# FFN units of an eleven-layer block kernel: high-weight products of four banks first, low-weight products last

### What does this kernel compute?

```python
def swiglu_ffn(x, w_gu, w_down):
    gate, up = jnp.split(x @ w_gu, 2, axis=-1)
    return (jax.nn.silu(gate) * up) @ w_down
...
h = swiglu_ffn(rms_norm(x, g[0]), ffn_w_gu[layer, 0], ffn_w_down[layer, 0])
...
h = swiglu_ffn(rms_norm(x, g[4]), ffn_w_gu[layer, 1], ffn_w_down[layer, 1])
```

### What was edited?

The products of a unit are issued in another order. All 32 wide products of its four banks come first; each panel's pair of banks now waits for the panel's high part (`hi_made`) and for its banks. Then come all 32 half-wide products, after a wait for the low part (`lo_made`) of each panel, and each bank's last half-wide product closes it and signals `tensor_done`. In the first unit the turn of unit 0's results (`between`) comes after the wide products of the gate panel. Number and size of the products are unchanged, and so is what ScalarE, VectorE and the DMA queues do, and in what order.

```diff
-        def pe_wide(pe, b, slot, m):
-
-            def product(k, low):
-                w = slice(k * PW + m * P, k * PW + m * P + P)
-                if low:
-                    return pe.matmul(bank[b][:, 0:T], w_lo[:, slot, w], act_hi[:, k, :], start=False, stop=False)
-                return pe.matmul(bank[b][:, :], w_hi[:, slot, w], act_both[:, k, :], start=k == 0, stop=k == KT - 1)
-            for k in range(KT - 1):
-                product(k, False)
+        def pe_wide_high(pe, b, slot, m):
+
+            for k in range(KT):
+                w = slice(k * PW + m * P, k * PW + m * P + P)
+                pe.matmul(bank[b][:, :], w_hi[:, slot, w], act_both[:, k, :], start=k == 0, stop=False)
+
+        def pe_wide_low(pe, b, slot, m):
+
             for k in range(KT):
-                product(k, True)
-            return product(KT - 1, False)
+                w = slice(k * PW + m * P, k * PW + m * P + P)
+                last = pe.matmul(bank[b][:, 0:T], w_lo[:, slot, w], act_hi[:, k, :], start=False, stop=k == KT - 1)
+            return last
...
             def pair(p, off, u0, i, between=None):
 
                 for j in range(2):
+                    pe.wait_ge(hi_made, p + (j + 1))
+                    for m in range(2):
+                        r = r0 + 2 + 4 * u0 + 2 * j + m
+                        pe.wait_ge(evacuated[r % BANKS], 2 * i + r // BANKS)
+                        pe_wide_high(pe, r % BANKS, (p0 + off + j) % RING, m)
+                    if j == 0 and between:
+                        between()
+                for j in range(2):
                     pe.wait_ge(lo_made, p + (j + 1))
                     for m in range(2):
                         r = r0 + 2 + 4 * u0 + 2 * j + m
-                        pe.wait_ge(evacuated[r % BANKS], 2 * i + r // BANKS)
-                        pe_wide(pe, r % BANKS, (p0 + off + j) % RING, m).then_inc(tensor_done, 1)
-                    if j == 0 and between:
-                        between()
+                        pe_wide_low(pe, r % BANKS, (p0 + off + j) % RING, m).then_inc(tensor_done, 1)
```

### Where does the old version spend its time?

The page is one execution under the profiler, slowest core; times in us unless marked ns, Lnnn a source line. Parts: engine busy times, 40 slices in busy tenths (PEclk is TensorE's granted clock), DMA queues, the critical chain, the costliest instruction groups (busy, mean ns, idle before and its releaser), DMA issues.

```text
span 2655.3 us, 45241 instructions
## 1 busy us (share of the span) xinstructions
PE 2617.9 (99%) x18380; PEld 2330.2 (88%) x18380; DVE 1802.4 (68%) x2201; ACT 1418.5 (53%) x1882; POOL 142.5 (5%) x229
## 2 busy tenths in 40 slices
PE   9999999999999999999999999999999999999999
PEld 8899989788898888889988888889988888889887
DVE  6676788766657666679757666666566676666765
ACT  6555567544555455458435455453445454455544
POOL 4000000100000000001210000000100000000000
PEclk9999999999999999999999999999999999999999
DMA  7187899655545555544215556555456555554553
GB/s 219 45 282 252 276 323 352 210 190 180 175 139 191 190 175 199 190 142 144 98 34 192 190 175 209 190 180 192 139 172 205 190 183 190 190 167 143 185 190 124
DMA packets 366196, 491.82 MB, mean 185 GB/s; under 512 B 12337, under 2 KB 321169, under 8 KB 366033
## 3 DMA queue, kind: packets, MB, share of 16 engines
q1 hardware_dynamic: 363008, 480.37, 54.6%
q0 software_dynamic: 2576, 7.97, 1.0%
q10 hardware_dynamic: 448, 1.12, 0.1%
HBM read 488.38 MB, written 1.05 MB: 184 GB/s over the span
## 4 chain that ended last, share of the span: by engine, by line
PE 91%; DVE 4%; ACT 3%; issue 1%; POOL 1%; DMA 0%; ACTq 0%; DVEq 0%; POOLq 0%
PE bank_all L368 22%; PE bank_all L367 11%; PE bank_all L347 8%; PE bank_all L349 8%; PE bank_all L348 8%; PE acc_all L347 8%; PE acc_all L349 8%; PE acc_all L348 8%; DVE w_lo L2062 1%; PE acc_all L3371 1%; PE bank_all L3379 1%; ACT w_hi L1947 1%; DVE w_lo L317 1%; PE bank_all L1846 0%; PE bank_all L1847 0%
## 5 line engine op out<-in xcount | busy, mean ns | idle before, releaser
L317 DVE TENSOR_TENSOR w_lo<-raw,w_hi 128x2048 fp32r<-128x2048 f32 x348 | 797.2, 2294 | 391.0 <-ACT w_hi L312 390.9
L312 ACT ACTIVATE w_hi<-raw 128x2048 fp32r<-128x2048 f32 x349 | 667.4, 1915 | 279.7 <-PE acc_all L349 222.5
L368 PE MATMUL bank_all<-act_both,w_hi 128*128 128x512 f32 x2560 | 654.8, 392 | 1.5 <-DVE w_lo L317 1.5
L368 PEld LDWEIGHTS bank_all<-act_both,w_hi 128*128 128x128 f32 x2560 | 465.2, 189 | 84.8 <-DVE w_lo L317 2.0
L367 PEld LDWEIGHTS bank_all<-act_both,w_lo 128*128 128x128 f32 x2560 | 349.2, 190 | 25.1
L347 PE MATMUL acc_all<-w_hi,mix_hi 128*128 128x512 f32 x920 | 360.9, 392 | 2.1 <-DVE mix_lo L3887 1.0
L349 PE MATMUL acc_all<-w_hi,mix_lo 128*128 128x512 f32 x920 | 358.5, 390 | 0.0
L348 PE MATMUL acc_all<-w_lo,mix_hi 128*128 128x512 f32 x920 | 358.1, 389 | 0.0
L367 PE MATMUL bank_all<-act_both,w_lo 128*128 128x256 f32 x2560 | 357.0, 282 | 0.0
L992 ACT ACTIVATE scratch<-bank_all 128x256 f32<-128x256 f32 x320 | 122.1, 385 | 426.4 <-PE bank_all L368 420.0
L347 PE MATMUL bank_all<-act_both,w_hi 128*128 128x256 f32 x1016 | 291.1, 286 | 5.7 <-DVEq L2201 2.1
(11 more groups left out here) (602 smaller groups left out, 3729.5 us busy)
## 6 DMA issues: line engine op xcount, KB each, us to landing
raw<-in_ffn_w_gu SPq DMA_DIRECT2D x176, 1024.0 KB, 5.1
raw<-in_ffn_w_down SPq DMA_DIRECT2D x88, 1024.0 KB, 5.0
raw<-in_ml_w_in SPq DMA_DIRECT2D x24, 1024.0 KB, 5.3
raw<-in_rt_w_in SPq DMA_DIRECT2D x24, 1024.0 KB, 5.1
raw<-in_w_up SPq DMA_DIRECT2D x20, 1024.0 KB, 6.5
raw<-in_w_down SPq DMA_DIRECT2D x19, 1024.0 KB, 5.6
raw<-in_w_gate SPq DMA_DIRECT2D x18, 1024.0 KB, 6.9
moe_raw<-in_w_gate SPq DMA_DIRECT2D x14, 1024.0 KB, 7.0
```

The source lines that it names most:

```text
L312: act.activation(w_hi[0:rows, slot, 0:size], raw[0:rows, slot, 0:size], ACT.Copy).then_inc(hi_made, 1)
L317: dve.tensor_tensor(w_lo[0:rows, slot, 0:size], raw[0:rows, slot, 0:size], w_hi[0:rows, slot, 0:size].bitcast(F32), ALU.subtract).then_inc ...
L368: return pe.matmul(bank[b][:, :], w_hi[:, slot, w], act_both[:, k, :], start=k == 0, stop=k == KT - 1)
```

### How long did it take before?

| | |
|---|---|
| measured time | 2659.18 us |
| profiled execution: time, span | 2657.14 us, 2655.3 us |
| TensorE (PE) busy | 2617.9 us, 99% |
| VectorE (DVE) busy | 1802.4 us, 68% |
| ScalarE (ACT) busy | 1418.5 us, 53% |
| wide products (L368), 2560 of them | 654.8 us busy |
| half-wide products (L367), 2560 of them | 357.0 us busy |
| granted TensorE clock, mean | 0.998 of full |

### What happened to the run time?

Slower: a run takes 1.2% more time than it did.

The changed kernel takes 2690.89 us (median of 4 runs, 2689.96 to 2694.16) where the kernel before takes 2659.48 us (4 runs, 2659.01 to 2659.80). The ratio is 1.0119, 95% interval 1.0107 to 1.0131: slower by 1.2%, 31.4 us. The profiled execution took 2691.8 us, its span is 2690.0 us, and the mean granted TensorE clock is 0.992 (0.998 before). TensorE's busy time rose from 2617.9 to 2629.4 us with the same 18380 products.

A forecast was written before the change was run, and what follows sets the result against it. The prediction took TensorE, 99% busy, to bound the kernel. It added 23.2 us of waits at FFN ends to 2659.2 us and took off 1.5 us, giving 2681 us; it predicted 2680 us, range 2673 to 2685.

The forecast's parts named there:

- the middle of an FFN: Inside an FFN, later bank closings delay silu, casts and slot refills by a few us, but other products cover that: no cost.
- The wait at the ends: At each FFN's last unit, hidden values come after 5.8 us in place of 2.9: TensorE stands 2.9 us, 23 us in all.
- the products behind the wait: After each FFN end, all that follows (norm, turn, next mixer) was to move with the wait; no further cost was summed.
- the first FFN's wait: In the first FFN, a wide product's one wait for a low part, 1.5 us, was to go.
- The changes of width: Three fewer width and bank changes in each of 80 units, about 0.03 us each, give back 7 us; faster by over 0.2%: 5%.

### Why the direction and the wait were forecast rightly, and the time came out above the range

**The main cause.** The new order closes the second gate bank of a unit 1.9 us before the unit's last product ends; before the change it closed 5.6 us before. The split of a further panel waits on ScalarE for the second gate bank (its slot), VectorE's half of that split follows, and by the order of VectorE's instructions the sums of the up banks come only after it. In the last unit of an FFN only 2.7 us of other products (12) cover this path. TensorE therefore stands 3.0 us at each of the eight FFN ends, 24.0 us in all, and behind six of these waits its clock falls to the lower level, behind the first for seven products. With the old order put back in the last unit alone the kernel took 2654.9 us; with the new order in the last unit alone, 2690.3 us, as the full change (2690.9). With the last unit grouped by panel, so that only the gate banks closed early again, it took 2655.2 us.

**Where no cost was forecast.** The forecast held that the middle of an FFN covers the later closings. That is right: there a unit takes 16.55 us in place of 16.61 us, and TensorE waits for nothing.

**The wait at the ends.** The forecast was 2.9 us more per FFN, 23 us, by adding the later split to sums, products, cast and low part. The wait is 3.0 us; with the new order in the last unit alone each FFN became 2.81 us longer, 22.5 us in all, since the kernel before already had a gap of about 0.3 us there. This step held.

**What failed: the products behind the wait.** The sum took for granted that everything behind the longer wait would only move, at the speed of before. Behind the first wait the products stepped by 0.43 us in place of 0.23 us for 3 us, at a granted clock of one half. Such a fall costs about 1.6 us (the stretches from FFN end to next FFN grew by 1.4 to 1.7 us where one lay, and by 0.0 and 0.1 us where none lay), and six of the eight waits had one: about 9.5 us that the sum had not. From the 2659.5 us of before, the 18.1 us by which the eight FFNs grew lead to 2677.6 us, inside the range of 2673 to 2685 us; with the falls it is 2687 us, outside it.

In the profiled execution, later by 34.7 us, waits less the gain in width were 18.1 us (forecast with the first FFN's wait: 21 to 22 us), the six falls 9.5 us, and 7.1 us lay in code without the change (below). With TensorE kept busy through the same wait by 13 products of no use, the FFNs were as long, the falls behind the waits were gone, and the kernel took 2677.3 us, 13.6 us less. In the traces 9.3 us of this are the six falls; the rest lies in code without the change.

The Trainium skill, page "TensorE: Matmul & The Clock Gate", section "What's actually happening", has the clock depend on how busy TensorE has recently been, with two states, 1.2 and 2.4 GHz. The trace agrees: 0.43 against 0.23 us a step, after 3.0 us of standing, and no such step where the standing was filled. What the forecast had was only a sum of waits; a new idle stretch on TensorE has a price of its own.

**The changes of width.** The forecast named up to 7 us as the way to a faster kernel. The gain is there and smaller: 0.06 us for each of 80 units, 4.8 us. In the unit of before, eight wide products took 1.84 us, which is 0.230 each; in the new order 32 took 7.25 us, 0.2266 each. The half-wide ones stayed at 0.119 to 0.120 us. The gain is what makes the two repaired kernels faster than before (ratios 0.9981 and 0.9980, intervals up to 0.9991 and 0.9990).

**The first FFN.** The wait of 1.5 us for a low part was to go. It went, but 0.76 us of waiting for VectorE's product of unit 0 and 0.42 us for a high part took its place, since TensorE reached the turn of unit 0 sooner. The first FFN gained 0.4 us over the others.

**Not from the change.** The profile after reaches the first FFN 3.6 us late, in code that is the same. It is 0.7 us late by 60 us; nearly all of the rest arises between 130 and 175 us, where the granted clock is below 1 in three rows of 5 us (130, 135 and 170) in place of one (130). The other kernels of this study reach the same point 1.9 to 5.2 us later than the one before. A further 3.5 us were lost within the RWKV mixer, which lies behind the third FFN; about half of them is a clock that stayed down longer there (1230 to 1240 at 0.66; before, 1215 to 1225 at 0.95 and 0.70), and the cause of the other half stays open. In the kernel with the new order in the last units alone this stretch lost nothing beyond the fall at its start. The medians are 31.4 us apart and the profiled executions 34.7 us, so between the medians only 3.8 us are left beside waits, gain in width and falls, if these were as large in the other runs, which have no trace. Why these stretches differ was not tested, nor why two of the eight waits brought no fall.

### What carries over to other kernels?

When the order of products is changed and their number is not, follow each closing signal to all that hangs on it: here it was not the banks' own readers but a slot's refill, queued on two engines ahead of them. Look first at the last unit of a loop, where the next unit's products no longer cover anything. And price a new wait of TensorE at more than its length: if it is some 3 us long, look for a fall of the granted clock behind it.

### What did the runs show of the hardware that was not expected?

A wait of 3.0 us in otherwise dense work was followed by the lower clock in 6 of 8 cases (changed kernel) and 5 of 8 (last unit alone), with waits of equal length each time; one fall cost about 1.6 us. Filling the wait with products kept the clock at 1.00. Going over from half-wide to wide products costs about 0.03 us each time, worked out from 8 x 0.230 against 8 x 0.2266 us. With three such changes fewer a unit of 16.6 us became 0.06 us shorter.
